# Every second weight piece of the late FFN groups through GpSimd's queue

### What does this kernel compute?

```python
D_MODEL, SEQ, D_FF = 2048, 512, 5632
x = _layernorm(DN_ALPHA * x + mix @ w_out[l], ln1_g[l], ln1_b[l])
gate, up = jnp.split(x @ w_gate_up[l], 2, axis=-1)
x = _layernorm(DN_ALPHA * x + (jax.nn.silu(gate) * up) @ w_down[l], ln2_g[l], ln2_b[l])
```

### Which lines change?

`by_second` picks every piece with an odd number from `gate` 12 to the one before the last four, 48 of the last 100. GpSimd issues them, after its other work, and SyncE the rest. The order of the stream, the slots and what each piece waits for stay. Each queue has its own set of semaphores, and `USE` counts how often a slot was filled by the same queue.

```diff
@@ -176,6 +176,14 @@
     _uses[_o[1]] = _uses.get(_o[1], 0) + 1
     USE.append(_uses[_o[1]])
     _open.append((freed(_n), _o[1], _n) + _o[3:])
+
+
+def by_second(n):
+
+    return AT["gate", 12] <= n < LAST - 3 and n % 2 == 1
+
+
+USE = [sum(SLOT[m] == SLOT[n] and by_second(m) == by_second(n) for m in range(n + 1)) for n in range(len(STREAM))]
 LAST_EARLY = max(n for n in range(len(STREAM)) if SLOT[n] == RAW_EARLY)
 LAST_SPARE = max(n for n in range(len(STREAM)) if SLOT[n] == RAW_SPARE)
 LAST_MIX = max(n for n in range(len(STREAM)) if SLOT[n] == RAW_MIX)
@@ -363,6 +371,7 @@
             return raw_mix[part][:, 0:WORDS[n]]
 
         loaded = [sem(f"loaded{i}") for i in range(N_SLOTS)]
+        second_loaded = [sem(f"second_loaded{i}") for i in range(N_SLOTS)]
         block_loaded = [sem(f"block_loaded{b}") for b in range(4)]
         block_hi = sem("block_hi")
         block_lo = sem("block_lo")
@@ -509,38 +518,50 @@
         def x1_turned(b):
             return psum[:, 3 + b, :].rearrange("p (k h t) -> p k h t", k=4, h=2)
 
+        def landed(eng, n):
+
+            if by_second(n):
+                eng.wait_ge(second_loaded[SLOT[n]], 16 * USE[n])
+            else:
+                eng.wait_ge(loaded[SLOT[n]], 16 * USE[n])
+
+        def fetch(eng, issuer, arrived, n):
+
+            before = BEFORE[n]
+            if isinstance(before, tuple):
+                there, piece = before
+                if there == "window":
+                    used(eng, "v", piece)
+                elif there == "scores":
+                    eng.wait_ge(score_done, 1)
+                elif there == "folding":
+                    eng.wait_ge(folded, 2)
+                elif there == "blocks":
+                    eng.wait_ge(cmp_used, 4)
+                elif there == "probabilities":
+                    eng.wait_ge(turned, N_TILES)
+                elif there == "keys":
+                    eng.wait_ge(scored, N_TILES)
+                elif there == "values":
+                    eng.wait_ge(pv_done, PV_COUNT[-1])
+                else:
+                    eng.wait_ge(mix_lo, KT)
+            elif before is not None:
+                let_go(eng, before)
+            if n < LAST:
+                issuer.dma_start(raw_of(n), stream[n][:, 0:WORDS[n]]).then_inc(arrived, 16)
+                return
+            for b in BLOCK_ORDER:
+                cols = slice(b * SEQ, (b + 1) * SEQ)
+                issuer.dma_start(raw_of(n)[:, cols], stream[n][:, cols]).then_inc(block_loaded[b], 16)
+
         block = ctx.enter_context(nc.Block())
 
         @block.sync
         def _(sp):
             for n in range(len(STREAM)):
-                before = BEFORE[n]
-                if isinstance(before, tuple):
-                    there, piece = before
-                    if there == "window":
-                        used(sp, "v", piece)
-                    elif there == "scores":
-                        sp.wait_ge(score_done, 1)
-                    elif there == "folding":
-                        sp.wait_ge(folded, 2)
-                    elif there == "blocks":
-                        sp.wait_ge(cmp_used, 4)
-                    elif there == "probabilities":
-                        sp.wait_ge(turned, N_TILES)
-                    elif there == "keys":
-                        sp.wait_ge(scored, N_TILES)
-                    elif there == "values":
-                        sp.wait_ge(pv_done, PV_COUNT[-1])
-                    else:
-                        sp.wait_ge(mix_lo, KT)
-                elif before is not None:
-                    let_go(sp, before)
-                if n < LAST:
-                    nc.sync.dma_start(raw_of(n), stream[n][:, 0:WORDS[n]]).then_inc(loaded[SLOT[n]], 16)
-                    continue
-                for b in BLOCK_ORDER:
-                    cols = slice(b * SEQ, (b + 1) * SEQ)
-                    nc.sync.dma_start(raw_of(n)[:, cols], stream[n][:, cols]).then_inc(block_loaded[b], 16)
+                if not by_second(n):
+                    fetch(sp, nc.sync, loaded[SLOT[n]], n)
             for b in range(2):
                 cols = slice(b * SEQ, (b + 1) * SEQ)
                 sp.wait_ge(row_ready, 2 + b + 1)
@@ -586,6 +607,9 @@
             let_go(pool, LAST_EARLY)
             nc.gpsimd.memset(hidden[:, :, :].bitcast(F32).rearrange("p k (c t) -> p k c t", t=OWN)[:, :, 0:5:2, :], 0.0)\
                 .then_inc(zeros_ready, 1)
+            for n in range(len(STREAM)):
+                if by_second(n):
+                    fetch(pool, nc.gpsimd, second_loaded[SLOT[n]], n)
 
         @block.tensor
         def _(pe):
@@ -725,7 +749,7 @@
             def block_products(a):
 
                 kv, n = a // 2, AT["cmp", a]
-                pe.wait_ge(loaded[SLOT[n]], 16 * USE[n])
+                landed(pe, n)
                 for l in range(16):
                     row, tile = 16 * (a % 2) + l, l % 4
                     to = psum[CMP_BLOCK * tile:CMP_BLOCK * (tile + 1), BLOCK_BANK, (2 + kv) * P:(3 + kv) * P]
@@ -1085,7 +1109,7 @@
                     at = SPLIT[done[0]]
                     if at in RING_NO and RING_NO[at] >= SPLIT_SLOTS:
                         act.wait_ge(piece_used, RING_NO[at] - SPLIT_SLOTS + 1)
-                    act.wait_ge(loaded[SLOT[at]], 16 * USE[at])
+                    landed(act, at)
                     nc.scalar.copy(parts_of(at)[0], raw_of(at)).then_inc(hi_done, 1)
                     done[0] += 1
 
@@ -1302,7 +1326,7 @@
                 hi = parts_of(n)[0]
                 act.wait_ge(piece_used, RING_NO[n] - SPLIT_SLOTS + 1)
                 if n < LAST:
-                    act.wait_ge(loaded[SLOT[n]], 16 * USE[n])
+                    landed(act, n)
                 for b in BLOCK_ORDER:
                     cols = slice(b * SEQ, (b + 1) * SEQ)
                     if n == LAST:
```

### Where does the old version spend its time?

One profiled execution on the slowest core, in us unless ns is written; L12 is line 12 of the kernel. 1 busy time (PEld: TensorE's weight loads), 2 busy tenths in 40 slices (PEclk: granted clock), 3 DMA queues, 4 the chain that ended last, 5 costly groups with the idle time before them and its releaser, 6 DMA issues.

```text
span 637.2 us, 6722 instructions; the slowest of 8 cores (631.5 to 637.2 us)
## 1 busy us (share of the span) xinstructions
PE 577.9 (91%) x2686; PEld 441.2 (69%) x2686; DVE 499.7 (78%) x407; ACT 408.4 (64%) x339; POOL 32.9 (5%) x27
## 2 busy tenths in 40 slices
PE   7899999999999998969999999999978979787794
PEld 6577776679987864647777677777756757565583
DVE  2666679869457797779797989898877778777795
ACT  3566645254368885767686877787766666666671
POOL 0000000023600012000000000000000000000000
PEclk9999999999999999899999999999998989999998
DMA  8999999896789999999999999999999999999960
GB/s 208 327 322 322 333 316 323 282 324 210 301 287 328 346 343 348 337 318 348 340 344 345 329 329 344 346 342 340 328 338 344 340 340 338 338 340 343 346 248 34
DMA packets 29663, 201.61 MB, mean 316 GB/s; under 512 B 3320, under 2 KB 3320, under 8 KB 7104
## 3 DMA queue, kind: packets, MB, share of 16 engines
q1 hardware_dynamic: 29232, 199.41, 93.3%
q0 software_dynamic: 400, 1.78, 0.8%
HBM read 200.65 MB, written 0.52 MB: 316 GB/s over the span
## 4 chain that ended last, share of the span: by engine, by line
PE 50%; DMA 25%; DVE 15%; ACT 6%; SPq 1%; issue 1%; DVEq 0%; ACTq 0%
DMA raw<-in_weights 11%; DMA raw_late<-in_weights 11%; ACT w_hi L1089 6%; DVE raw_low L503 5%; PE psum L641 4%; PE psum L684 4%; DVE raw_late_low L503 4%; PE psum L686 4%; PE psum L685 4%; PE psum L642 4%; DMA raw_mix<-in_weights 3%; DVE raw_last_low L503 3%; PE psum L604 3%; PE psum L606 3%; PE psum L605 3%; PE psum L704 2%
## 5 line engine op out<-in xcount | busy, mean ns | idle before, releaser
L1089 ACT CAST w_hi<-raw 128x2048 fp32r<-128x2048 f32 (+2 forms) x84 | 155.6, 1859 | 102.3 <-DMA raw<-in_weights 34.3
L503 DVE TENSOR_TENSOR raw_low<-raw,w_hi 128x2048 fp32r<-128x2048 f32 (+1 forms) x80 | 178.5, 2238 | 53.2 <-ACT w_hi L1089 52.8
L641 PE MATMUL psum<-w_hi,own 128*128 128x512 f32 x400 | 168.7, 422 | 33.3 <-DVE raw_last_low L503 12.3
L641 PEld LDWEIGHTS psum<-w_hi,own 128*128 128x128 f32 x400 | 76.9, 192 | 74.4 <-DVE raw_low L503 17.9
L503 DVE TENSOR_TENSOR raw_late_low<-raw_late,w_hi 128x2048 fp32r<-128x2048 f32 x48 | 110.1, 2297 | 19.5 <-ACT w_hi L1089 19.4
L1089 ACT CAST w_hi<-raw_late 128x2048 fp32r<-128x2048 f32 x48 | 91.4, 1909 | 31.5 <-DMA raw_late<-in_weights 18.9
L503 DVE TENSOR_TENSOR raw_last_low<-raw_last,w_hi 128x2048 fp32r<-128x2048 f32 x36 | 81.9, 2288 | 13.7 <-ACT w_hi L1089 13.7
L1089 ACT CAST w_hi<-raw_last 128x2048 fp32r<-128x2048 f32 x37 | 70.4, 1909 | 27.0 <-DMA raw_last<-in_weights 17.6
L684 PE MATMUL psum<-w_hi,hidden 128*128 128x512 f32 x176 | 71.2, 405 | 6.4 <-DVE raw_low L503 4.1
L642 PE MATMUL psum<-raw_low,own 128*128 128x512 f32 x188 | 74.7, 397 | 0.0
L686 PE MATMUL psum<-w_hi,hidden 128*128 128x512 f32 x176 | 68.6, 390 | 0.0
(11 more groups left out here) (247 smaller groups left out, 842.8 us busy)
## 6 DMA issues: line engine op xcount, KB each, us to landing
raw<-in_weights SPq DMA_DIRECT2D x85, 1024.0 KB, 19.0
raw_late<-in_weights SPq DMA_DIRECT2D x48, 1024.0 KB, 25.6
raw_last<-in_weights SPq DMA_DIRECT2D x38, 1024.0 KB, 27.6
raw<-in_x SPq DMA_DIRECT2D x6, 512.0 KB, 15.5
raw_spare<-in_weights SPq DMA_DIRECT2D x3, 1024.0 KB, 13.4
raw_early<-in_weights SPq DMA_DIRECT2D x3, 768.0 KB, 13.2
raw<-in_weights SPq DMA_DIRECT2D x3, 768.0 KB, 9.2
raw_early<-in_weights SPq DMA_DIRECT2D x2, 1024.0 KB, 9.2
```

Of the source, the lines that this page charges most:

```text
L503: engine.tensor_tensor(lo, raw_of(n), hi.bitcast(F32), ALU.subtract).then_inc(done, 1)
L641: nc.tensor.matmul(psum[:, bank, :], own[:, k, :], hi[:, cols], start=k == 0, stop=False)
L1089: nc.scalar.copy(parts_of(at)[0], raw_of(at)).then_inc(hi_done, 1)
```

### What were the times without the change?

| | before |
|---|---|
| time, median of 3 runs | 642.85 us (640.31 to 643.97) |
| profiled execution's own time | 638.98 us |
| its span | 637.2 us |
| PE busy | 577.9 us (91%) |
| DVE busy | 499.7 us (78%) |
| ACT busy | 408.4 us (64%) |
| POOL busy | 32.9 us (5%) |
| moved by SyncE's queue | 199.41 MB, 93.3% of the 16 engines' span |
| moved by GpSimd's queue | 1.78 MB, 0.8% |
| HBM read | 200.65 MB |

### What was predicted before the run?

Transfers were taken to bound the kernel from 300 us on: 100 pieces at 3.08 us each take 308 us, and the change removes no byte, so the time stays about 641 us; range 633 to 653 us.

### Did it help?

Slower: a run takes 1.0% more time than it did.

| | before | after |
|---|---|---|
| time, median of 4 runs each | 641.58 us | 648.43 us |
| ratio to before | | 1.0103 (95% interval 1.0069 to 1.0137) |
| mean span of the 8 cores | 634.3 us | 641.9 us |
| slowest span | 637.2 us | 644.4 us |
| PE / DVE / ACT busy | 577.9 / 499.7 / 408.4 us | 576.3 / 497.7 / 406.2 us |

A forecast was written before the change was run, and what follows sets the result against it.

The forecast's parts named there:

- no change, 641 us: Whole kernel: moving 48 pieces to GpSimd's queue removes no byte, so no change that counts, about 641 us.
- the likeliest case: Whole kernel: time within 0.5% of before, chance 0.42, against 0.28 for faster and 0.30 for slower.
- Transfers bound the late stretch: From 300 us on: transfers set the pace, with DMA share 1.00 and 341 to 344 GB/s.
- a half share: Second queue beside SyncE's at 67 us: about 170 GB/s, half of the engines' rate, from two short transfers.
- the prediction's terms: GpSimd's queue: about 170 GB/s beside SyncE's, plus about 6.6 us of fixed delay per transfer.
- the delay of its queue: GpSimd's queue: about 6.6 us of fixed delay, hidden with some ten pieces under way.
- a piece and its neighbour in the other queue land together: FFN stream: a piece sharing the engines lands up to 3 us later, the pair together; the end does not see it.
- five pieces in each queue: Late stretch: some ten pieces under way (34 us by 3.08), five in each queue.
- The prediction's way to a slower end: GpSimd's half slower than 170 GB/s, SyncE out of free slots: 333 GB/s, 650 us; slower by over 0.5% had 0.30.
- SyncE's issue: Late stretch: SyncE's own instructions are not in the 308 us sum of transfers.

### Why the prediction missed

- **The outcome.** The forecast was no change, 641 us; measured was 648.4 us, slower by 1.03% (0.69% to 1.37%). That lies inside the range of 633 to 653 us, and slower had a chance of 0.30, but the likeliest case was wrong.
- **What held.** Transfers bound the late stretch: DMA share 1.00 before and after, 341 and 342 GB/s at 500 to 540 us. With both queues filled they moved the same, 6.67 and 6.66 MB between 450 and 490 us. Every second piece in each queue asks for that anyway; the better sign of a half share is that GpSimd's first pieces, with hardly one of their own ahead, landed after 11.7 to 13.0 us, where the prediction's terms give 12.8 us: 6.2 us for 1.049 MB at 170 GB/s, half of the rate, and 6.6 us of fixed delay. The Trainium skill, "DMA: Bandwidth & Descriptors", section "Queues, rings and completion order", says that each DMA engine takes turns between the queues that have work for it, a packet at a time. These times agree with such turns; no run here shows the single packets in turn. GpSimd issued a piece in 0.53 us, and the delay of its queue cost no rate: 342 GB/s at 500 to 540 us.
- **The step that failed.** The prediction said that a piece and its neighbour in the other queue land together, at most 3 us late, so that the end does not see it. It counted five pieces in each queue and overlooked that SyncE's queue had its backlog already, about five pieces or 16.4 us from issue to landing in the kernel before, when GpSimd's began with none. The newcomer's pieces landed first, and the gap stayed: SyncE's pieces landed after 28.1 us and GpSimd's after 13.0 us at 290 to 330 us, and after 48.6 against 33.5 us at 450 to 490 us. That is 15 us instead of 3, about five pieces of the stream at 3.08 us each.
- **The main cause.** Pieces of the FFN's stream land out of the order in which they are used, at a nearly unchanged rate. So compute falls behind the transfers, and what it is behind at the end is added to the time. ScalarE, the first to use a piece, has its last wait for a transfer at 597.5 us instead of 617.7 on the slowest core, with twelve pieces to convert and multiply instead of two (6 to 12 over the eight cores, instead of 2 on seven of them), and the kernel needs 25.3 us behind its last transfer instead of 18.8, by the estimate from the bytes moved. With GpSimd loading only the last 12 of its pieces, where SyncE's backlog is largest, the kernel was 1.47% slower, the transfers ended 1.2 us earlier than before, and 31.0 us followed, with 16 to 18 pieces left at the last wait. With GpSimd's 36 earlier pieces alone the ratio was 0.998, with 2 left: the order heals after the last of them, and compute, which has slack there (TensorE was busy 33.8 us of 40 before), catches up. With all 48 through GpSimd but each held back until the piece five places ahead had landed, the ratio was 1.003, with 5 left and 20.8 us behind the last transfer. So the same bytes through the same queues, nearly in order, win back about two thirds of the loss.
- **The rival that was named.** The prediction's way to a slower end was a falling rate, 333 instead of 341 GB/s, with 308 us growing to 315 and the time to 650 us; on its own 641 us those 7 us make 648. The time was near by luck, for the reason was another. From 300 to 600 us the cores average 340 GB/s before and 338 after, which is at most 300 us times 2/340, or 1.8 us; the kernels with 36 pieces and with all 48 held back had 340 again, so it is no fixed price of the second queue. By the Trainium skill, "DMA: Bandwidth & Descriptors", section "Issuing engines are not separate DMA queues", issuing from several engines saves only the issuing time. A sum by that section alone would also have come to about 641 us, an estimate, and missed the order. SyncE's issue was not a term of the prediction's sum, and the transfers, which set the pace, moved no faster without half of it.

### What carries over to other kernels?

Where a stream is bound by its transfers, count not only bytes and rate but which piece lands last before it is needed: DMA engines that carry a later piece ahead of the one that is needed show a share of 1.00 and still starve the consumer. When a second queue joined one that had a backlog, it overtook by about that backlog, and the gap was the same 15 us some 160 us later. Tying the newcomer to what has landed, or returning to one queue for the last 28 pieces, won most or all of the loss back here; letting both start empty was not tried. To see it, look for the consumer's last wait for a transfer: the work left after it is the real tail. The time from issue to landing by queue shows it only where both issue freely: held back, GpSimd's pieces took 18 us beside SyncE's 48, a wider gap than 15, and little was lost.

### What did the runs show beyond that?

- Disorder cost nothing in the middle and all of its price at the end: 36 pieces early 0.998, 12 pieces late 1.015. It was not the same disorder, though, 10 to 12 us of skew between 450 and 490 us in the first and 38 us in the second. Where transfers set the pace, compute that starved can make it up, if enough pieces follow.
- A short time from issue to landing can be the bad sign. In the kernel with the late part alone GpSimd's pieces landed in 11.5 us and SyncE's in 49.9, and its ratio of 1.015 was the highest of all, though its interval overlaps that of the changed kernel.
- TensorE was also granted a lower clock while it starved: 0.83 at 500 to 540 us in that kernel, a mean between the levels of 1.2 and 2.4 GHz, with PE busy 24.2 us of these 40 and 32.7 of the 40 before. Before the change the same stretch had 0.96, with PE busy 33.8 us. What this clock adds to the time was not isolated; from 600 to 626 us it was 1.00 on all eight cores of that kernel.
